# A final combine stage with its residual input kept on chip, unrolled, and its last product split over three engines

**Profiler page.** How to read it: one execution, slowest core, us unless ns; L and a number is a source line. 1 busy time by engine, 2 the same in 40 slices (tenths; PEclk the granted TensorE clock), 3 DMA queues, 4 the chain that set the end, 5 groups by cost and what they waited for, 6 DMA issues and landing times. The chain is left out here.

```text
span 3635.6 us, 42884 instructions
## 1 busy us (share of the span) xinstructions
PE 3277.4 (90%) x15804; PEld 2506.6 (69%) x15805; DVE 1373.2 (38%) x1912; ACT 1084.0 (30%) x1717; POOL 624.0 (17%) x488
## 2 busy tenths in 40 slices
PE   5899999999599999988999999899799499999970
PEld 4677888888489999976777777777688344444430
DVE  6544386477334444432232222334222411111117
ACT  3455211111133333323434343336332011111113
POOL 3110111111322212201101010034322100001004
PEclk8999999999799999998999999999899599999995
DMA  2211211120222323223121211643232456896429
GB/s 111 90 57 66 70 59 68 65 81 35 86 86 80 96 84 81 83 76 147 62 79 64 79 61 39 210 150 123 104 118 104 170 196 235 316 347 241 167 116 375
DMA packets 164061, 443.15 MB, mean 122 GB/s; under 512 B 13361, under 2 KB 70721, under 8 KB 147937
## 3 DMA queue, kind: packets, MB, share of 16 engines
q1 hardware_dynamic: 137760, 345.90, 28.0%
q0 software_dynamic: 16928, 61.52, 4.5%
q10 hardware_dynamic: 9216, 33.56, 2.3%
HBM read 310.12 MB, written 130.81 MB: 121 GB/s over the span
## 5 line engine op out<-in xcount | busy, mean ns | idle before, releaser
L145 PE MATMUL front_pp<-h_hi,front_w_hi 128*128 128x512 f32 (+1 forms) x1152 | 455.7, 396 | 27.5 <-POOL h_lo L483 27.5
L146 PE MATMUL front_pp<-h_lo,front_w_hi 128*128 128x512 f32 (+1 forms) x1152 | 451.6, 392 | 0.0
L147 PE MATMUL front_pp<-h_hi,front_w_lo 128*128 128x512 f32 (+1 forms) x1152 | 451.4, 392 | 0.0
L2134 PE MATMUL moe_pu<-moe_wa,moe_xT 128*128 x832 | 368.3, 596 | 4.6 <-issue 2.9
L583 DVE SCALAR_TENSOR_TENSOR front_work<-front_work,front_taps 128x2048 f32<-128x2048 f32 x120 | 312.4, 2604 | 4.3
L2134 PEld LDWEIGHTS moe_pu<-moe_wa,moe_xT 128*128 128x128 f32 x832 | 158.8, 191 | 205.0 <-issue 205.0
L145 PEld LDWEIGHTS front_pp<-h_hi,front_w_hi 128*128 128x128 f32 (+1 forms) x1152 | 217.3, 189 | 77.4 <-POOL h_lo L483 20.2
L146 PEld LDWEIGHTS front_pp<-h_lo,front_w_hi 128*128 128x128 f32 (+1 forms) x1152 | 217.3, 189 | 48.1 <-issue 1.9
L147 PEld LDWEIGHTS front_pp<-h_hi,front_w_lo 128*128 128x128 f32 (+1 forms) x1152 | 217.2, 189 | 47.2
L487 POOL TENSOR_TENSOR front_w_lo<-front_raw,front_w_hi 128x1024 fp32r<-128x1024 f32 x37 | 110.7, 2993 | 701.4 <-ACT front_w_hi L379 701.4
L2153 PE MATMUL moe_py<-moe_wb,moe_prodT 128*128 x416 | 194.8, 611 | 37.5 <-issue 24.7
(11 more groups left out here) (341 smaller groups left out, 6106.3 us busy)
## 6 DMA issues: line engine op xcount, KB each, us to landing
moe_wa<-in_w_dram SPq DMA_DIRECT2D x32, 2048.0 KB, 11.0
moe_wb<-in_w_dram SPq DMA_DIRECT2D x32, 1024.0 KB, 6.9
y_blocks<-moe_y ACTq DMA_DIRECT2D x52, 512.0 KB, 6.0
mix_gate<-wide SPq DMA_DIRECT2D x48, 512.0 KB, 3.9
wide<-front_work SPq DMA_DIRECT2D x20, 1024.0 KB, 6.4
front_raw<-in_w_blocks_dram SPq DMA_DIRECT2D x37, 512.0 KB, 4.3
kept<-front_work SPq DMA_DIRECT2D x12, 1024.0 KB, 6.4
delta_qkv<-kept SPq DMA_DIRECT2D x48, 256.0 KB, 11.6
```

The costliest lines, as they stand in the source:

```text
L145: eng.matmul(out, w_hi(k), x_hi(k), start=(k == 0), stop=False)
L146: eng.matmul(out, w_hi(k), x_lo(k), start=False, stop=False)
L147: last = eng.matmul(out, w_lo(k), x_hi(k), start=False, stop=(k == n - 1))
L2134: last = pe.matmul(pu[:, p, :], xT[:, p, k * P:(k + 1) * P], wa[:, bass.ds(slot, 1), k, :].rearrange("p a n -> p (a n)"), start=(k == 0), ...
```

**Old kernel.**

| what | value |
|---|---|
| median of three runs | 3637.35 us (3635.1 to 3637.62) |
| the profiled execution's own time | 3637.21 us |
| its span | 3635.6 us |
| PE busy | 3277.4 us (90%) |
| DVE busy | 1373.2 us (38%) |
| ACT busy | 1084.0 us (30%) |
| POOL busy | 624.0 us (17%) |
| first instruction of `combine` | 3543.1 us |

**Computes.**

```python
        x = x + merged @ w_out[l]                    # this x is "x2" in the kernel
        h2 = rms_norm(x, norm_ffn[l])
        x = x + hierarchical_moe(h2, ...)            # two of 32 experts per token, gated
    return rms_norm(x, norm_final)

def rms_norm(x, g):
    xf = x.astype(jnp.float32)
    y = xf * lax.rsqrt(jnp.mean(xf * xf, axis=-1, keepdims=True) + EPS)
    return (y * g.astype(jnp.float32)).astype(x.dtype)
```

**Change tried.** x2 gets a buffer of its own for all 16 tiles, [128, 16, 1024], which lives through the last two phases. SyncE loads it during `experts`, two tiles after each four experts' weights. `combine` loads no x2. Its loops are written out tile by tile, so the copies of indices and gates to fixed places fall away. Even tiles get their last product on VectorE as before; for odd tiles ScalarE scales the sum into one row buffer and GpSimd multiplies that by the norm's weights, in between its gathers.

```diff
 # experts
+    TILES = NT * SLOTS // N_EXP
         def _(sp):
             with sp.Fori(0, N_EXP // SLOTS) as i:
                 for p in range(SLOTS):
                     ...
+                for s in range(TILES):
+                    t = i * TILES + s
+                    sp.dma_start(x2_all[:, bass.ds(t, 1), :], x2_dram[bass.ds(t, 1)].rearrange("a p d -> p a d")).then_inc(x2_in, 16)
+            sp.wait_ge(x2_in, NT * 16)
 # combine, SyncE
-            for p in range(B):
-                load(p, p)
-            with sp.Fori(0, NT // B - 1) as i:
-                for p in range(B):
-                    store(i * B + p, p)
-                    load(i * B + (p + B), p)
-            ...
+            for t in range(NT):
+                sp.wait_ge(e["odd_ready"] if t % 2 else e["even_ready"], t // 2 + 1)
+                sp.dma_start(out[t], res[:, t % B, :]).then_inc(stored[t % B], 16)
 # combine, GpSimd
-            with pool.Fori(0, NT // B) as i:
-                for p in range(B):
-                    t = i * B + p
-                    pool.wait_ge(e["free"], t + 1)
-                    pool.sem_inc(e["alone"], 1)
-                    pool.tensor_copy(dest[:, p, :], c.dest[:, bass.ds(t, 1), :].rearrange("p a s -> p (a s)")).then_inc(e["dest_ready"], 1)
-                    ...
+            def last_product(t):
+                pool.wait_ge(e["scaled"], t // 2 + 1)
+                if t >= B:
+                    pool.wait_ge(stored[t % B], t // B * 16)
+                pool.tensor_tensor(res[:, t % B, :], scaled_row[:, :], nl[:, :], ALU.mult).then_inc(e["odd_ready"], 1)
+            for t in range(NT):
+                if t >= B:
+                    pool.wait_ge(e["summed"], t - B + 1)
+                for s in range(2):
+                    pool.indirect_dma_start(out=ys[:, t % B, s, :], out_offset=None, in_=y_rows,
+                                            in_offset=bass.IndirectOffsetOnAxis(ap=c.dest[:, t, s:s + 1], axis=0)).then_inc(y_in[t % B], 16)
+                if t == B - 1:
+                    pool.wait_ge(nl_in, 16)
+                done = t - B
+                if done > 0 and done % 2:
+                    last_product(done)
+            for t in range(NT - B, NT):
+                if t % 2:
+                    last_product(t)
 # combine, ScalarE
+            def scale(t):
+                act.wait_ge(e["rs_done"], t + 1)
+                if t > 1:
+                    act.wait_ge(e["odd_ready"], t // 2)
+                act.activation(scaled_row[:, :], sum_[:, t % B, :], ACT.Copy, scale=rs[:, t:t + 1]).then_inc(e["scaled"], 1)
+            for t in range(NT):
+                act.wait_ge(e["summed"], t + 1)
+                act.activation(junk[:, :], sum_[:, t % B, :], ACT.Square, accum_out=ss[:, t:t + 1]).then_inc(e["squared"], 1)
+                act.wait_ge(e["squared"], t + 1)
+                act.activation(sd[:, t:t + 1], ss[:, t:t + 1], ACT.Sqrt, scale=1.0 / D, bias=c.eps[:, 0:1]).then_inc(e["sd_done"], 1)
+                if t and (t - 1) % 2:
+                    scale(t - 1)
+            scale(NT - 1)
 # combine, VectorE
-                dve.tensor_copy(gate[:, p, :], tile_of(c.gates, t).rearrange("p a s -> p (a s)")).then_inc(e["gate_ready"], 1)
+                dve.wait_ge(y_in[t % B], t // B * 32 + 32)
+                dve.scalar_tensor_tensor(out=one[:, t % 2, :], in0=ys[:, t % B, 0, :], scalar=c.gates[:, t, 0:1], in1=x2_all[:, t, :], op0=ALU.mult, ...
...
+            def finish(t):
+                dve.wait_ge(e["sd_done"], t + 1)
+                dve.reciprocal(rs[:, t:t + 1], sd[:, t:t + 1]).then_inc(e["rs_done"], 1)
+                if t % 2 == 0:
+                    ...
+                    dve.scalar_tensor_tensor(out=res[:, t % B, :], in0=sum_[:, t % B, :], scalar=rs[:, t:t + 1], in1=nl[:, :], op0=ALU.mult,
+                                             op1=ALU.mult).then_inc(e["even_ready"], 1)
+            for t in range(NT):
+                add(t)
+                if t:
+                    finish(t - 1)
+            finish(NT - 1)
```

More of the change, by code:

```diff
@@ L2031, in _, with experts @@
             do(dve.tensor_copy(c.place_token[:, :], places[:, 0:NB]))
-def experts(nc, c, h2_rows, w13, w2, y_dram):
+def experts(nc, c, h2_rows, w13, w2, y_dram, x2_dram, x2_all):
     KE = DE // P
+    TILES = NT * SLOTS // N_EXP
     with Phase(nc, "moe") as ph:
@@ L2051, in experts @@
         none, cleared, none_ready = ph.sb("none", [P, D]), ph.sem("cleared"), ph.sem("none_ready")
+        x2_in = ph.sem("x2_in")
         block = ph.block()
@@ L2288, in _, with combine @@
             copy_y(last * SLOTS + 3, 1)
-def combine(nc, c, x2_dram, y_rows, nl_row, out):
+def combine(nc, c, x2_all, y_rows, nl_row, out):
     B = 4
@@ L2296, in combine @@
         nl = ph.sb("nl", [P, D])
[L2297 to L2303, removed]
+        ys = ph.sb("ys", [P, B, 2, D])
+        one, sum_, res, scaled_row = ph.sb("one", [P, 2, D]), ph.sb("sum", [P, B, D]), ph.sb("res", [P, B, D]), ph.sb("scaled_row", [P, D])
+        junk = ph.sb("junk", [P, D])
+        ss, sd, rs = ph.sb("ss", [P, NT]), ph.sb("sd", [P, NT]), ph.sb("rs", [P, NT])
+        nl_in, y_in, stored = ph.sem("nl_in"), ph.sems("y_in", B), ph.sems("stored", B)
+        names = ("half", "summed", "squared", "sd_done", "rs_done", "scaled", "even_ready", "odd_ready")
         e = {n: ph.sem(n) for n in names}
@@ L2326, in _ @@
-            for p in range(B):
-                store(NT - B + p, p)
-            for p in range(B):
-                sp.wait_ge(stored[p], NT // B * 16 + 16)
+            for t in range(NT):
+                sp.wait_ge(e["odd_ready"] if t % 2 else e["even_ready"], t // 2 + 1)
+                sp.dma_start(out[t], res[:, t % B, :]).then_inc(stored[t % B], 16)
+            for p in range(B):
+                sp.wait_ge(stored[p], NT // B * 16)
         @block.gpsimd
         def _(pool):
-            with pool.Fori(0, NT // B) as i:
-                for p in range(B):
-                    t = i * B + p
-                    pool.wait_ge(e["free"], t + 1)
-                    pool.sem_inc(e["alone"], 1)
-                    pool.tensor_copy(dest[:, p, :], c.dest[:, bass.ds(t, 1), :].rearrange("p a s -> p (a s)")).then_inc(e["dest_ready"], 1)
[L2340 to L2344, removed]
@@ L2360, in _, with add @@
         def _(dve):
[L2361 to L2368, removed]
-                dve.tensor_copy(gate[:, p, :], tile_of(c.gates, t).rearrange("p a s -> p (a s)")).then_inc(e["gate_ready"], 1)
-                dve.wait_ge(e["gate_ready"], t + 1)
-                dve.scalar_tensor_tensor(out=one[:, p, :], in0=ys[:, p, 0, :], scalar=gate[:, p, 0:1], in1=x2[:, p, :], op0=ALU.mult,
+            def add(t):
+                dve.wait_ge(y_in[t % B], t // B * 32 + 32)
+                dve.scalar_tensor_tensor(out=one[:, t % 2, :], in0=ys[:, t % B, 0, :], scalar=c.gates[:, t, 0:1], in1=x2_all[:, t, :], op0=ALU.mult,
@@ L2372, in add @@
                                          op1=ALU.add).then_inc(e["half"], 1)
                 dve.wait_ge(e["half"], t + 1)
-                dve.scalar_tensor_tensor(out=sum_[:, p, :], in0=ys[:, p, 1, :], scalar=gate[:, p, 1:2], in1=one[:, p, :], op0=ALU.mult,
-                                         op1=ALU.add).then_inc(e["summed"], 1)
[L2376 to L2393, removed]
+                if t >= B:
+                    dve.wait_ge(e["squared"], t - B + 1)
+                    if t % 2:
+                        dve.wait_ge(e["scaled"], (t - B) // 2 + 1)
+                    else:
+                        dve.wait_ge(e["even_ready"], (t - B) // 2 + 1)
@@ new lines, in add @@
+                dve.scalar_tensor_tensor(out=sum_[:, t % B, :], in0=ys[:, t % B, 1, :], scalar=c.gates[:, t, 1:2], in1=one[:, t % 2, :], op0=ALU.mult,
+                                         op1=ALU.add).then_inc(e["summed"], 1)
+            def finish(t):
+                dve.wait_ge(e["sd_done"], t + 1)
+                dve.reciprocal(rs[:, t:t + 1], sd[:, t:t + 1]).then_inc(e["rs_done"], 1)
+                if t % 2 == 0:
+                    dve.wait_ge(e["rs_done"], t + 1)
+                    if t >= B:
+                        dve.wait_ge(stored[t % B], t // B * 16)
+                    dve.scalar_tensor_tensor(out=res[:, t % B, :], in0=sum_[:, t % B, :], scalar=rs[:, t:t + 1], in1=nl[:, :], op0=ALU.mult,
+                                             op1=ALU.mult).then_inc(e["even_ready"], 1)
@@ L2396 @@
+            dve.wait_ge(nl_in, 16)
+            for t in range(NT):
[3 more added lines that the diff above has]
+            finish(NT - 1)
 class Constants:
@@ L2451, in build @@
         dispatch(nc, c)
-        experts(nc, c, h2_dram.rearrange("t p d -> (t p) d"), a["w13"], a["w2"], y_dram)
-        combine(nc, c, x2_dram, y_dram.rearrange("b p d -> (b p) d"), a["nl_row"], a["out"])
+        x2_all = sb("x2_all", [P, NT, D])
```

(2 more changed lines are left out.)

**Predicted.** DMA bounds the last stage before; after, GpSimd at 8.9 us a pair: six pairs end at 3607, last products near 3621, store 4 us, so the end moves from 3635.6 to about 3625. Predicted 3626.5 us, range 3618 to 3634.

**Effect.** Change in run time: -0.35%.

The kernel after takes 3624.36 us (median of 6 runs, 3622.06 to 3626.3); the kernel before took 3637.48 us beside it. The ratio is 0.9965 (95% interval 0.9952 to 0.9978): 13 us less.

What follows compares the result with a forecast made beforehand.

Steps and rivals of the forecast that it cites:

- The transfers set the pace before, and 20 us of them leave: Last stage: DMA sets the pace at some 419 GB/s; sixteen x2 loads taken out, 8.4 MB, are 20 us.
- The row of 12.27 us: Last stage before: VectorE's wait for a reloaded x2 tile, 12.27 us of one round of four tiles.
- The loads cost nothing in the expert stage: Expert stage: TensorE is busy throughout and loads queue behind weights that come well ahead; nothing charged.
- VectorE loses half of its last products and is no bound: Last stage: VectorE gives up half of its last products and does not set the pace.
- GpSimd needs 8.9 us for a pair of tiles: Last stage: GpSimd becomes a bound; gathers and product take 8 us at least, with waits 8.9 us a pair.
- 2.96: Last stage: GpSimd's one product per pair of tiles, taken as 2.96 us from the nearest row.
- The gaps between gathers: Last stage, GpSimd: about 0.1 us between the four gathers of a pair, 5 us with them.
- the four times 1.16 us of the prediction: Last stage, GpSimd: four gathers started per pair of tiles, 1.16 us each.
- The wait for the scaled row: Last stage: GpSimd's product waits for a square (1.06 us), a scaling of like size and a sum.
- the 9.5 us: Last stage: a gather, which the sum needs, takes up to 9.5 us to land.
- The last products end near 3621 us, the kernel 4 us later: Kernel's end: last two odd products, in series behind the last sums, end near 3621; last store takes 4 us more.
- The way to the other side: x2 loads delay weights 2 us per expert round, product takes 4 us beside VectorE: about 3645 us; slower 0.07.

**Why the prediction was right, and which of its steps were not.**

The prediction was 3626.5 us (3618 to 3634); measured were 3624.36. The main cause of the measured 13 us is that the sixteen x2 loads left the last stage, and that its loops, now written out, no longer slow the gathers. With these loads put back into the stage, everything else as in the change, the kernel took 3643.35 us (ratio to before 1.0017, interval 1.0007 to 1.0026) in place of 3624.36 us (0.9965). Neither half is enough alone. Beside the kernel before on the same chip, the loads moved and nothing else gave 3631.65 us against 3638.96, the loops written out and nothing else 3635.91 us against 3638.28, and both together, without the shared product, 3618.42 us against 3638.96. The shared product took some of that back.

- *The transfers set the pace before, and 20 us of them leave.* Right: the stage moved at about 419 GB/s before, and the loops written out alone, with the loads still there, made it no faster. The trace after shows 220 to 417 GB/s in its middle. But the stage grew shorter by 10 us only (92.5 to 82.3): what the transfers gave up, the engines took. Nearly half of the 10 us comes at the start: VectorE's first sum begins 7.9 us into the stage, and began 12.5 us into it before, when the first gathers shared the transfers with x2 loads. The row of 12.27 us that the prediction read as VectorE's wait is the transfer's own length. VectorE was busy for 10.3 of it, and for 63.4 of the 73 us from 3557 to 3630 us.
- *The loads cost nothing in the expert stage.* Right. In the 690 us up to 3540 us TensorE was busy for 626.8 us before and 627.1 after, with the same 1832 matmuls.
- *VectorE loses half of its last products and is no bound.* Wrong; this is the step that failed. In five pairs of tiles from 3564.8 to 3607.8 us VectorE was busy for 42.2 of 42.9 us. Eight of its last products took 24.7 us, where sixteen had taken 20.6: a product that starts beside GpSimd's lasts 3.37 us, not 1.28, and ends 1.08 us after GpSimd's has ended. That this is an exclusion and no effect of the queue's order was shown by six spare GpSimd products that nothing waits for: in a kernel with all products on VectorE they lengthened its products by 8.6 us in sum, and the kernel by 7.9 us. Nor is it that both products read the same row of weights: with the x2 loads back in the stage GpSimd's product met VectorE's sums, which do not read that row, and a sum took 3.24 us. The page "SBUF — State Buffer" of the Trainium skill, section "Who interferes with whom", says that a VectorE instruction with two SBUF inputs contends with a GpSimd instruction that reads SBUF, and calls the lock between them exclusive. The trace agrees, with 3.37 us where 1.28 and 2.35 one after the other would be 3.63.
- *GpSimd needs 8.9 us for a pair of tiles.* Near in size (8.57 measured), but by luck in part, as the errors of its terms cancelled. The product took 2.35 us and not 2.96; the trace of before had other GpSimd operations of this size, on two tensors, at 2.37 to 2.39 us. The gaps between gathers were 0.30 us and not 0.1, as the trace of before already showed (4.9 us in all, before sixteen second gathers). The gather behind VectorE's product took 1.79 us and the other three 0.94, which in sum is the four times 1.16 us of the prediction. The wait for the scaled row was 0.56 us, where the prediction's total leaves 0.9 us for it; the 9.5 us that it took as a gather's longest time to landing is the median, and that fell to 6.8. GpSimd and VectorE wait for each other, so that the pair is as long on both.
- *The last products end near 3621 us, the kernel 4 us later.* Right: 3621.07 and 3624.7 us. With all products on VectorE the stretch from the last sum to the end was 6.6 us, with sharing 10.8.
- *Not in the sum: the index copies that the written-out loops drop.* With the loads moved and the loops kept, GpSimd set the pace in the middle of the stage, at 4.67 us a tile, of which the copy and the time until the next gather are 1.4 to 1.8 us. The prediction took GpSimd's gathers as already free of this, which was right for the change as a whole, but it gave all of the gain to the loads. That the copies are what the loops cost is read from the trace; no run took them out alone.
- *The way to the other side* (delayed weights, a 4 us product beside VectorE) did not happen: GpSimd's product took 2.35 us. The two engines did meet, but it was VectorE's product that grew.

How much the sharing costs is known less well than its sign. Without it the ratio is 0.9950 (0.9933 to 0.9966), with it 0.9965 and 0.9969, and the intervals overlap a little; the ratios put its cost at 5.5 to 7 us. The sign is clear from the two kernels with the x2 loads in the stage, which differ in the sharing alone: 1.0017 (1.0007 to 1.0026) with it, 0.9994 (0.9984 to 1.0003) without. The traces bear it out by 0.75 us a pair and 4.2 us at the end.

**What to carry to other kernels.**

Move a load out of a stage whose DMA rate is flat at its highest value, and then look at once for the engine that comes next: here it was GpSimd with its small index copies, and behind it VectorE, whose busy time before (63.4 of 73 us in the middle of the stage) already pointed to it. Before work of two-input instructions is shared between VectorE and GpSimd, look in the trace for the two running side by side at their usual length; where they take turns, the sharing gave nothing here, and lengthened the chain at the end. A spare instruction that no engine waits for is a cheap way to tell contention from dependence.

**What the runs showed of the hardware.**

Beside VectorE's instructions with two SBUF inputs, a gather on GpSimd is slower, too. One that started 0.11 us or more after such an instruction began ended 0.80 to 0.93 us after that instruction's end, and so took 0.93 to 2.01 us, depending on how much of the instruction was left. With VectorE idle a gather took 0.93 to 0.96 us. One that starts in the last 0.1 us of such an instruction takes 0.93 to 0.95 us, and the instruction behind it still takes 1.28 us. Even GpSimd's copy of 128 x 2 indices took 0.95 us beside VectorE's product with x2 on chip and the loops kept, against 0.19 us at the start of the same stage, where VectorE was idle.
